# Values of two recurrences projected with tokens on partitions, and a shorter router before the experts

### What does this kernel compute?

```python
z = a @ w_in                                    # a = rms_norm(x)
q1, k1, v1, g1, r1, q2, f2, i2, g2 = split(z)   # v1 and i2: 512 columns each
i2h = silu(i2)
# two gated linear recurrences of four heads each: keys k_end, values v1 and i2h
att = where(causal, q_r @ k_r.T, 0); o = att @ v + (q * exp(b)) @ s_prev; u = k_end.T @ v
h = x + concat(o1, o2) @ w_out
# mixture of experts, top 4 of 32
xt = rms_norm(h)
logits = xt @ w_router + b_router               # (T, 32)
top_v, top_i = top_k(logits, 4); gates = softmax(top_v)
# each token goes to its 4 experts: gate/up (1024 x 2048), clamped SwiGLU, down (1024 x 1024)
```

### What does the change do?

v1 and i2 (groups 3 and 4) are computed with tokens on partitions: aT is the stationary operand and whole weight rows of 512 columns are moved; the 32 sample tokens go to four 32-row strips of a bank. The transposes of the values and their copies go, i2's sigmoid and product read PSUM, and the transposes of the per-layer embeddings move behind the first late projection. In the router the logits of two chunks go to two strips of a bank and are added by the matmul that turns them (against `fold`), VectorE adds squares 0 to 6, and the sample rows are transposed with the others. The members of the top four are found by `match_replace`, with the softmax over the 32 logits times membership. The third tile's rank stands between the gathers of tile 0 and tile 1, the token count inside expert 0, and the first gather is split over banks so that it is copied in four parts instead of two.

```diff
+                if i // G in ROW_GROUPS:
+                    j = i % G
+                    src = w[0, 2 * j * P:(2 * j + 2) * P, c0 - j * P:c0 - j * P + G * P].rearrange("(k p) n -> p k n", p=P)
+                    sp.dma_start(w_rows(j), src).then_inc(w_loaded[j], 16)
+                    return
...
-            copy_groups(3, 4)
+            act.wait_ge(z_done, 4 * G)
+            act.copy(tok[:, 0:TT, 0:BANK], ps[:, Z_BANK[3]:Z_BANK[3] + TT, :])
+            act.copy(v_smp[:, 0], ps[:, Z_BANK[3] + TT, 0:P]).then_inc(z_copied, G)
             act.wait_ge(d3_ready, 1)
             act.activation(e_end, lam, ACT.Exp).then_inc(e_ready, 1)
-            copy_groups(4, 5)
-            act.wait_ge(z_copied, LATE)
-            act.activation(acc[:, 0:G, :], z_i2, ACT.Sigmoid).then_inc(sig_ready, 1)
+            act.preload_act_table_set("sigmoid_and_others")
+            act.wait_ge(z_done, LATE)
+            act.activation(i2_sig[:, 0:TT * BANK], ps[:, Z_BANK[4]:Z_BANK[4] + TT, :].rearrange("p b n -> p (b n)"), ACT.Sigmoid)
+            act.activation(i2_sig[:, TT * BANK:TT * BANK + P], ps[:, Z_BANK[4] + TT, 0:P], ACT.Sigmoid).then_inc(sig_ready, 1)
...
+            def project_rows(g, k):
+
+                w = w_rows(k // 2)[:, k % 2, :]
+                for t in range(TT):
+                    mm(ps[:, Z_BANK[g] + t, :], aT[:, k, t * P:(t + 1) * P], w, k == 0, k == KD - 1)
+                for h in range(G):
+                    ins = mm(ps[h * S:(h + 1) * S, Z_BANK[g] + TT, 0:P], aT[:, k, L:T], w[:, h * P:(h + 1) * P], k == 0, k == KD - 1)
+                if k % 2:
+                    ins.then_inc(z_done, 1)
+
+            pe.wait_ge(gs_bias, 1)
+            for g in ROW_GROUPS:
+                if g == 4:
+                    pe.wait_ge(z_copied, 3 * G)
+                for k in range(KD):
+                    if k % 2 == 0:
+                        pe.wait_ge(w_loaded[k // 2], 16 * (g + 1))
+                    project_rows(g, k)
...
+            pe.wait_ge(ke_copied, 1)
+            project_late(0, LATE_BANK[0])
+
+            pe.wait_ge(v_ready, 1)
+            for c in range(PLE // P):
+                for t, (t0, n) in enumerate(tiles):
+                    ins = pe.transpose(ps[:, c, t0:t0 + n], p_tok[0:n, t, c * P:(c + 1) * P], ident[0:n, 0:n])
+            ins.then_inc(pT_done, 1)
+            project_late(1, LATE_BANK[1])
+
+            pe.wait_ge(ke_copied, NT)
             pe.wait_ge(pT_copied, 1)
-            project_late(0, 6)
-
-            pe.wait_ge(v_ready, 1)
-            for t in range(TT):
-                pe.wait_ge(ke_copied, t + 1)
-                for c in range(HEADS):
-                    ins = pe.transpose(ps[:, 2 * t + c // 4, (c % 4) * P:(c % 4 + 1) * P], z_v[:, c, t * P:(t + 1) * P], ident[:])
-                ins.then_inc(vt_done, 1)
-            pe.wait_ge(ke_copied, NT)
-            for i in range(2):
-                for j in range(4):
-                    ins = mm(ps[j * S:(j + 1) * S, 4, i * P:(i + 1) * P], z_v[:, 4 * i + j, L:T], ident[:], True, True)
-            ins.then_inc(vt_done, 1)
-            project_late(1, 7)
-
-            pe.wait_ge(v_copied, NT)
+            pe.wait_ge(z_copied, KEPT + 1)
...
-            def stream_chunk(c):
-
-                pe.wait_ge(sq_ready, SQ0 + c + 1)
-                pe.wait_ge(xg_ready, c + 1)
-
-                ins = mm(ps[E:2 * E, SUM_BANK[1], 0:T], ones[:, 0:E], squares[:, c, :], c == 0, c == KD - 1)
-                if c == KD - 1:
-                    ins.then_inc(ss_ready, 1)
-                ins = mm(ps[0:E, 1, 0:T], w_rt[:, c, :], aT[:, c, :], c == 0, c == KD - 1)
-                if c == KD - 1:
+            def stream_pair(c):
+
+                pe.wait_ge(xg_ready, c + 2)
+                if c == KD - 2:
+                    pe.wait_ge(sq_ready, SQ0 + KD)
+                    mm(ps[2 * E:3 * E, SUM_BANK[1], 0:T], ones[:, 0:E], squares[:, KD - 1, :], False, True).then_inc(ss_ready, 1)
+                for k in range(2):
+                    ins = mm(ps[k * E:(k + 1) * E, 1, 0:T], w_rt[:, c + k, :], aT[:, c + k, :], c == 0, c == KD - 2)
+                if c == KD - 2:
                     ins.then_inc(lg_done, 1)
...
-                chunks = range(0 if c == 4 else c - 1, c)
-                for k in chunks:
-                    stream_chunk(k)
-                for k in chunks:
-                    for t in range(TT):
+                if c % 2 == 0:
+                    for k in range(0 if c == 4 else c - 2, c, 2):
+                        stream_pair(k)
+                for k in range(0 if c == 4 else c - 2, c if c % 2 == 0 else 0):
+                    for t in range(NT):
                         rows_chunk(k, t)
-            stream_chunk(KD - 1)
-            for t in range(TT):
+            pe.wait_ge(row_summed, 1)
+            mm(ps[2 * E:3 * E, SUM_BANK[1], 0:T], ones[:, 0:E], squares[:, 0, :], True, False)
+            for t in range(NT):
+                rows_chunk(KD - 2, t)
+            stream_pair(KD - 2)
+            for t in range(NT):
                 rows_chunk(KD - 1, t).then_inc(xn_done, 1)
-            pe.wait_ge(h_ready, KD)
-            for c in range(KD // 2):
-                rows_chunk(c, TT)
 
             pe.wait_ge(lgs_ready, 1)
+            pe.wait_ge(fold_ready, 1)
             for t, (t0, n) in enumerate(tiles):
-                ins = pe.transpose(ps[0:n, 1, t * E:(t + 1) * E], lgs[:, t0:t0 + n], ident[0:E, 0:E])
+                ins = mm(ps[0:n, ROUTE_BANK, t * E:(t + 1) * E], lgs[:, t0:t0 + n], fold[0:2 * E, :], True, True)
             ins.then_inc(lg_done, 1)
             pe.wait_ge(rinv_ready, 2)
             for t, (t0, n) in enumerate(tiles):
-                ins = pe.transpose(ps[0:n, 0, t * P:t * P + E], rinv[0:E, t0:t0 + n], ident[0:E, 0:E])
-            ins.then_inc(rc_done, 1)
-            for c in range(KD // 2, KD):
-                ins = rows_chunk(c, TT)
-            ins.then_inc(xn_done, 1)
+                cols = slice(RC_COL + t * E, RC_COL + (t + 1) * E)
+                pe.transpose(ps[0:n, ROUTE_BANK, cols], rinv[0:E, t0:t0 + n], ident[0:E, 0:E])
+            mm(ps[S:2 * S, ROUTE_BANK, cols], rinv[0:E, L:T], ident[0:E, 0:E], True, True).then_inc(rc_done, 1)
 
...
-            pe.wait_ge(lgs_ready, 2)
-            pe.wait_ge(rc_copied, 2)
+            pe.wait_ge(h_ready, KD - 1)
             pe.wait_ge(bias_ready, 1)
             add_bias()
...
-            keep_busy(XN_BANK[0], 3)
...
+            rank(0)
+            rank(1)
             pe.wait_ge(xn_copied, TT)
-            for s, (_, m) in enumerate(tiles):
-                ins = mm(ps[0:1, COUNT_BANK, 0:E], ones[0:m, 0:1], memb[0:m, s, :], s == 0, s == NT - 1)
-            ins.then_inc(rank_done, 1)
-
-            pe.wait_ge(xn_copied, NT)
-            pe.wait_ge(tok_zeroed, 2)
-            pe.wait_ge(rows_zeroed, 1)
 
             def gather_first(i):
 
                 if i == 1:
-                    pe.wait_ge(cnt_ready, 1)
-                w = HALF_Q * SLOTS
+                    pe.wait_ge(xs_copied, 2)
                 for t in range(NT):
-                    pe.wait_ge(sel_ready, t + 1)
+                    if i == 0:
+                        pe.wait_ge(sel_ready, t + 1)
+                    if i == 0 and t == TT:
+                        pe.wait_ge(xn_copied, NT)
+                        pe.wait_ge(tok_zeroed, 2)
+                        pe.wait_ge(rows_zeroed, 1)
                     for c in range(4):
-                        ins = mm(ps[:, XG_BANK + i, c * w:(c + 1) * w], tok[:, t, (4 * i + c) * P:(4 * i + c + 1) * P],
-                                 sel[:, t, 0:HALF_Q].rearrange("p x s -> p (x s)"), t == 0 and c == 0, t == NT - 1)
-                ins.then_inc(xg_done, 1)
+                        x0 = (2 * i + c % 2) * P
+                        ins = mm(ps[:, XG_BANK + c // 2, x0:x0 + P], tok[:, t, (4 * i + c) * P:(4 * i + c + 1) * P],
+                                 sel[:, t, 0:HALF_Q].rearrange("p x s -> p (x s)"), i == 0 and t == 0 and c % 2 == 0, t == NT - 1)
+                        if t == NT - 1 and c % 2:
+                            ins.then_inc(xg_done, 1)
+                    if i == 0 and t == 0:
+                        rank(TT)
...
                         gather_first(1)
+                        count_tokens()
...
                 act.wait_ge(xg_done, i + 1)
-                act.copy(xsT[0][:, 4 * i:4 * i + 4, 0:HALF_Q, :], ps[:, XG_BANK + i, :].rearrange("p (c x s) -> p c x s", c=4, x=HALF_Q)) \
+                src = ps[:, XG_BANK + i % 2, i // 2 * 2 * P:(i // 2 + 1) * 2 * P]
+                act.copy(xsT[0][:, 2 * i:2 * i + 2, 0:HALF_Q, :], src.rearrange("p (c x s) -> p c x s", c=2, x=HALF_Q)) \
                     .then_inc(xs_copied, 1)
...
+            def copy_kend(t):
+
+                dve.wait_ge(ke_done, t + 1)
+                src = ps[:, KEND_BANK[t]:KEND_BANK[t] + 2, :].rearrange("p b n -> p (b n)")[:, 0:KU * P] if t < TT \
```

(215 more changed lines are left out.)

64 lines of the change are left out of this document (26 added, 38 removed).

### What did one profiled run look like?

How to read it: one execution, slowest core, us unless ns; L and a number is a source line. 1 busy time by engine, 2 the same in 40 slices (tenths; PEclk the granted TensorE clock), 3 DMA queues, 4 the chain that set the end, 5 groups by cost and what they waited for, 6 DMA issues and landing times.

```text
span 1173.8 us, 12271 instructions
## 1 busy us (share of the span) xinstructions
PE 1111.9 (95%) x5262; PEld 546.1 (47%) x5263; DVE 304.1 (26%) x575; ACT 190.9 (16%) x346; POOL 20.6 (2%) x45
## 2 busy tenths in 40 slices
PE   9999999999999999999998899999989999989997
PEld 6777676444444443333333333444334343433356
DVE  3155742312221231112111221122112111212135
ACT  3152151111111111111111111111111111101133
POOL 3003000000000000000000000000000000000000
PEclk9999999999999999999999999999999999999999
DMA  9463799899999999999999999999999999999941
GB/s 240 126 167 86 230 313 391 314 422 411 425 412 429 427 428 428 428 428 427 427 427 435 428 428 430 428 428 430 428 430 429 430 432 430 429 430 422 427 198 42
DMA packets 77904, 437.90 MB, mean 373 GB/s; under 512 B 6220, under 2 KB 54616, under 8 KB 56856
## 3 DMA queue, kind: packets, MB, share of 16 engines
q1 hardware_dynamic: 74224, 434.01, 90.3%
q10 hardware_dynamic: 3304, 2.55, 0.8%
q0 software_dynamic: 320, 0.53, 0.2%
HBM read 432.35 MB, written 4.72 MB: 372 GB/s over the span
## 4 chain that ended last, share of the span: by engine, by line
PE 57%; DMA 42%; ACT 1%; issue 0%; DVE 0%; DVEq 0%
PE ps L1093 55%; DMA ring<-in_w_gu 29%; DMA ring<-in_w_dn 7%; DMA late_pair<-in_w_dn 2%; DMA ring<-in_w_ple_gate 2%; PE ps L1558 1%; DMA tok<-in_x_prompt 0%; PE ps L1114 0%; PE ps L1393 0%; PE ps L1720 0%; PE ps L1595 0%; PE ps L1207 0%; PE ps L1194 0%; ACT aT L956 0%; ACT tok L1074 0%
## 5 line engine op out<-in xcount | busy, mean ns | idle before, releaser
L1093 PE MATMUL ps<-ring,aT 128*64 128x512 f32 x976 | 218.8, 602 | 14.8 <-DMA ring<-in_w_gu 13.4
L1093 PE MATMUL ps<-ring,s 128*64 128x512 f32 x912 | 203.7, 599 | 15.5 <-DMA ring<-in_w_gu 15.5
L1093 PE MATMUL ps<-ring,wst 128*64 128x512 f32 x768 | 172.7, 595 | 15.5 <-DMA ring<-in_w_dn 15.5
L2093 DVE TENSOR_SCALAR wst<-ps 128x512 f32<-128x512 f32 x32 | 22.1, 692 | 459.4 <-PE ps L1093 459.4
L1093 PEld LDWEIGHTS ps<-ring,aT 128*64 128x64 f32 x976 | 69.6, 138 | 151.7 <-issue 130.0
L1093 PEld LDWEIGHTS ps<-ring,s 128*64 128x64 f32 x912 | 63.5, 138 | 144.1 <-issue 118.5
L1093 PEld LDWEIGHTS ps<-ring,wst 128*64 128x64 f32 x768 | 55.1, 137 | 125.2 <-issue 111.9
L1093 PE MATMUL ps<-aT,wst 128*128 128x288 f32 x384 | 97.6, 410 | 0.0
L989 ACT ACTIVATE wst<-wst 128x512 f32<-128x512 f32 x32 | 20.2, 630 | 472.5 <-DVE wst L2093 472.5
L1093 PE MATMUL ps<-sel,tok 128*128 128x256 f32 (+1 forms) x432 | 93.4, 358 | 0.0
L1093 PEld LDWEIGHTS ps<-aT,wst 128*128 128x128 f32 x384 | 71.6, 190 | 21.6 <-issue 1.2
(11 more groups left out here) (271 smaller groups left out, 696.9 us busy)
## 6 DMA issues: line engine op xcount, KB each, us to landing
ring<-in_w_gu SPq DMA_DIRECT2D x30, 4096.0 KB, 22.0
ring<-in_w_gu SPq DMA_DIRECT2D x58, 2048.0 KB, 22.1
ring<-in_w_dn SPq DMA_DIRECT2D x47, 2048.0 KB, 26.6
late_pair<-in_w_dn SPq DMA_DIRECT2D x15, 2048.0 KB, 26.7
late_pair<-in_w_gu SPq DMA_DIRECT2D x9, 2048.0 KB, 18.1
wst<-in_w_in SPq DMA_DIRECT2D x28, 512.0 KB, 4.0
ring<-in_w_ple_gate SPq DMA_DIRECT2D x4, 1024.0 KB, 26.5
ring<-in_state_hgrn SPq DMA_DIRECT2D x4, 512.0 KB, 6.1
```

The lines of the kernel that those rows point to most:

```text
L1093: return pe.matmul(o, lhsT, rhs, start=start, stop=stop, skip_group_check=True)
L2093: dve.tensor_scalar(gbuf, ps[:, gu_bank(e, 0), :], SWIGLU_LIMIT, None, ALU.min).then_inc(gate_ready, 1)
```

### How long did it take before?

| | before |
|---|---|
| median of 3 runs | 1174.62 us (1174.17 to 1174.96) |
| profiled execution, its own time | 1175.96 us |
| its span in the trace | 1173.8 us |
| TensorE busy | 1111.9 us, 95% of the span |
| VectorE busy | 304.1 us, 26% |
| ScalarE busy | 190.9 us, 16% |
| read from memory | 432.35 MB |
| mean granted TensorE clock | 0.992 of 2.4 GHz |

### What was predicted before the run?

TensorE was taken to bound the kernel where the change acts. Savings of 2.0 + 1.0 + 0.3 + 1.1 + 1.1 = 5.5 us, 5.2 expected to reach the end, gave 1169.4 us, range 1167.0 to 1172.2.

### Faster or slower?

Change in run time: +0.18%.

The change made the kernel slightly slower: 1177.47 us median of 17 runs (1176.23 to 1179.81), against 1175.14 us of 17 runs of the kernel before. The ratio is 1.0018, with a 95% interval of 1.0011 to 1.0024, so 1.3 to 2.8 us. The profiled execution has a span of 1175.9 us, 2.1 us more than before, and read the same 432.35 MB.

What follows compares the result with a forecast made beforehand.

Steps and rivals of the forecast that it cites:

- The step that failed: Projections of v1 and i2: 1152 columns either way, up to 1 us more for short pieces; net 2.0 us saved.
- The allowance for the pieces: In the projections of v1 and i2, the short 32-wide sample pieces cost up to 1 us more.
- a row of packed transposes: Profile row of the kernel before, 0.65 us for sixteen passes, cited against strips costing like whole matmuls.
- The rival: New projection: four strips cost like whole 128-column matmuls, 15 us instead of 5, ending about 1179 us; slower 0.04.
- The transposes of the values: Between projections and attention: the values' transposes go, 1.91 us and 0.65 us.
- The output projection and its router work: Sixteen slots of sums and logits become about ten, 1.5 us, less 0.5 us for sample transposes: 1.0 us saved.
- The chain behind the last chunk: Router work after the output projection's last chunk: shortens by 0.3 us.
- The top four: Router, logits to membership: striking out replaces index, compare and two additions, 3.15 us to 2.0, 1.1 us saved.
- Ranks and first gather: Before the first expert matmul: fewer ranks, earlier gathers, no count, about 0.8 us; halved first copy, 0.3 us.
- The restart of the weight stream: Experts' weight stream restarts once TensorE has used its first slot, so earlier gains bring it forward, up to several microseconds.

Runs made afterwards that it cites:

- the values' half alone: Only the edits projecting v1 and i2 with tokens on partitions, router as before, against the kernel before: 1178.57 us, ratio 1.0029.
- the router's half alone: Only the router's edits, with the values turned by transposes as before, against the kernel before: 1174.84 us, ratio 0.9995.

### Why was the prediction wrong?

**The main cause.** The change is slower because the new projection of v1 and i2 (the values of the two recurrences) goes from full-array matmuls to four 32-wide strips, one group of strips for each of its 16 weight rows, and back, and each such round costs TensorE 0.34 us beside the columns. The two projections take 36.2 us instead of 31.0, more than the 2.4 us that the dropped transposes and the 1.45 us that the shorter router give back. With the strips of two weight rows put together (8 rounds, the same matmuls) they took 33.5 us, and with those of four rows (4 rounds) 32.2 us; the kernel then ran at 0.9993 and at 0.9970 of the kernel before, where the whole change ran at 1.0018. With 0.34 us for each of four rounds taken off, 32.2 us becomes 30.8 us, so without the rounds the new form costs what the old one did.

**The step that failed.** The forecast said that v1 and i2 stream 1152 columns a weight row either way, that this is no change, "with up to 1 us more for the short 32-wide pieces", and took 2.0 us off for the values, the 2.56 us of their transposes less 0.56 us for those pieces. The count of columns was right: the 512-column passes took 0.43 us each, the rate of the 288-column ones. The allowance for the pieces was the error: it was at most 1 us and measured 5.2 us. The forecast names no row for it. What it held against dear pieces was a row of packed transposes in the kernel before, sixteen strip passes in 0.65 us, which stood in one run. That row holds one changeover for sixteen passes; the new code has one for every eight, with four full passes between. The trace after shows it in the loader: full loads come one pass ahead of their matmul, the strips' loads only 0.95 us behind the last full one. Of the 6.8 us between the forecast of 5.5 us less and the 1.3 us more that TensorE's terms came to, the values are 4.8 us (2.0 less forecast, 2.8 more measured) and the router 2.0 us (3.5 less forecast, 1.45 less measured).

The Trainium skill, "TensorEngine Tiling (Array Packing)", section Tiling Modes, states that changing the tiling mode, not just the tile, drains the TensorE. The traces here agree, with 0.34 us for going to strips and back; the page gives no figure.

**The rival had the right place.** The strongest way to a slower kernel was named as strips that cost like whole matmuls, about 15 us instead of 5, and an end at 1179 us. They do run beside each other: with the strips of four weight rows together the loads of 32 strip passes take 0.81 us. All 16 groups of strips cost 36.2 - 27.6 = 8.6 us, between the two figures (with 14 of the groups left out the projections took 28.7 us, and 27.6 us is that less the two groups that stayed). 3.2 us of the 8.6 are the strip passes and 5.4 us the 16 rounds. So the rival had the place but not the mechanism, and that it ends near the measured 1177.5 us is in part luck: the forecast's other terms were too high as well. It was dismissed by the row of packed transposes.

**The transposes of the values.** Forecast 2.56 us, measured 2.4 us (13.54 to 11.13 us between projections and attention). Right; PE's rows there show no wait on ScalarE or VectorE.

**The output projection and its router work.** Forecast 1.0 us less; measured 0.3 us (36.29 to 36.01 us up to the end of the last chunk). Pairing the logits and moving the sums to VectorE gave 1.6 us there (3.3 to 1.7 us in PE's rows), near the forecast's 1.5 us; the sample rows drawn in took 1.3 us, where it had allowed 0.5 us. They come in two forms. The first four are transposes and go to partitions 0 to 31:

```profile
187.34 1.53 PE L1426 MATMUL ps<-ident,aT 128*128 128x128 f32 x12
188.71 7.93 PE L1120 MATMUL ps<-acc,late_pair 128*128 128x288 f32 x32
```

PE's loader by shape, for the same twelve:

```profile
L1426 PEld LDWEIGHTS ps<-ident,aT x12: 97/140/143, 187.3 to 188.5; 128*128 128x128 f32 x8, 128*32 128x32 f32 x4
```

These twelve, four 32-wide ones between eight full ones, take 1.37 us, and the eight alone took 0.94 us before: 0.11 us for each sample row, the time of its 128 columns, and no changeover. The next ones are matmuls of two passes and go to partitions 32 to 63. Behind the projection of the seventh chunk:

```profile
197.18 0.44 PE L1426 MATMUL ps<-ident,aT 128*128 128x128 f32 x2
197.54 0.41 PE L1120 MATMUL ps<-ident,aT 128*32 128x128 f32 x2
197.88 0.44 PE L1426 MATMUL ps<-ident,aT 128*128 128x128 f32 x2
198.25 0.41 PE L1120 MATMUL ps<-ident,aT 128*32 128x128 f32 x2
198.58 4.15 PE L1120 MATMUL ps<-acc,late_pair 128*128 128x288 f32 x16
```

Two full transposes and such a sample row take 0.70 us (197.18 to 197.88), and the two alone took 0.27 us before (190.49 to 190.76): 0.43 us for each sample row, where the columns of its two passes are 0.22 us by the rate above. It looks like the same changeover, somewhat cheaper, but no run took these apart, so this is argued only. The two forms together show that a 32-wide operand alone doesn't cost a changeover; whether it is the place of the strip or the matmul instead of the transpose that does, no run separates.

**The chain behind the last chunk.** Forecast 0.3 us shorter; it is 0.6 us longer (from the last addition to h to the first logits, 3.42 us before, 4.01 us after). The matmuls that add and turn the paired logits take 0.80 us where three transposes took 0.34 us, and the turned scales wait behind them:

```profile
205.16 0.80 PE L1120 MATMUL ps<-fold,reset 64*128 64x32 f32 x6
205.90 0.33 PE L1461 MATMUL ps<-ident,rinv 32*128 32x32 f32 x3
206.16 0.24 PE L1120 MATMUL ps<-ident,rinv 32*32 32x32 f32 x2
```

The scales themselves were ready at 205.05 + 0.44 = 205.49 us. No run took this apart; that the longer matmuls make the delay is read from the rows.

**The top four.** Forecast 1.1 us, measured 1.26 us (3.15 to 1.89 us): right.

**Ranks and first gather.** Forecast 1.1 us, measured 0.5 us (from membership to the first expert matmul, 5.36 to 4.86 us). The third tile's rank was moved, not removed: it still stands between two gathers, at 210.96 us.

**The restart of the weight stream.** The forecast had the stream follow TensorE's first expert matmul. Right where it restarts, and in both directions: in all six kernels with the full samples the next reload of a slot is issued 3.7 us behind that matmul (before 215.32 behind 211.64 us, after 217.21 behind 213.53), whether it came at 209.0 or at 215.0 us. To the end of the kernel it holds to within 2 us: from that matmul on, four kernels took 962.2 to 962.4 us, the values' half alone 964.2 (in the slowest of its nine executions) and the router's half alone 963.9, and nothing shows why. So a gain as small as the router's 1.46 us isn't shown to reach the end: with the router's half alone the ratio was 0.9995 (0.9985 to 1.0005), which holds it and holds no gain.

By terms, the change costs 5.2 - 2.4 - 1.45 = 1.3 us, the lower edge of the measured 1.3 to 2.8 us. The other 0.8 us to the middle of that interval is not assigned. The time ahead of the changed groups differs between profiled executions by as much: the first projection started between 10.9 and 12.3 us, and from there to the changed groups it was 51.6 us before and after, but 50.5 us with the router's half alone and with the strips of two rows together, whose granted clock from 12 to 20 us was 1.00 instead of 0.81 and 0.80.

### What carries over to other kernels?

Count changeovers between matmuls on the full array and matmuls in strips beside columns, and put strips of the same kind in one run: here each round cost 0.34 us, and putting the strips of four rows together turned a kernel 0.2% slower into one 0.3% faster. A row that prices a short form in a long run of its own does not price it between others. And an experiment that leaves out values must not let the data steer the kernel to another path.

### What did the hardware show that I had not expected?

Going from 128x128 matmuls to four 128x32 strips and back costs 0.34 us at a granted clock of 1.00 (2.4 GHz), over the passes themselves. It shows as two gaps of the weight loader, 0.76 us ahead of the strips (0.24 us between full loads) and 0.20 us behind them, and in no wait of PE, whose busy share stays full. Within a run of strips the loads follow each other about every 25 ns (32 in 0.81 us). Transposes with a 32-wide operand, written to partitions 0 to 31 between full transposes, showed nothing of the kind: 0.11 us each, and no gap of the loader.
